# Attention's first unit computed inside the projection, and where buffers lie in a 128-byte line

## The chip, the cores and the metric

The kernel runs on the 8 NeuronCores of one Trainium2 chip as one program without collectives. Each core computes 256 of the 2048 tokens of the result. A core has five engines that run side by side and wait for each other through semaphores: PE (TensorE: matmuls and transposes into PSUM), ACT (ScalarE), DVE (VectorE), POOL (GpSimd) and SP, which here issues every DMA. The metric is the device time of the slowest core in microseconds (us).

## The reference, cut to what matters

Two transformer blocks follow each other. The change touches the seam between the first block's input projection and its attention:

```python
h = rms_norm(x, mix_norm_g[i])
u = h @ w_in[i]                                   # 1024 -> 4096 columns
dq, dk, dv, bq, bk, bv, z = jnp.split(u, IN_SPLIT_IDX, axis=-1)
...
lam = (jnp.exp(jnp.sum(lambda_q1[i] * lambda_k1[i])) - jnp.exp(jnp.sum(lambda_q2[i] * lambda_k2[i])) + lam_init)
a = diff_attention(dq, dk, dv, lam, diff_slopes)  # softmax(q0 k0 - slope*dist) - lam * softmax(q1 k1 - slope*dist), times v
...
b = dilated_attention(bq, bk, bv, dil_slopes)
y = jnp.concatenate([a, b], axis=-1) * jax.nn.silu(z)
x = x + y @ w_out[i]
```

After it come a gated embedding and the second block (windowed attention), which the change does not edit.

## The kernel before, in words

All matmuls of the projections work in float32 split into a high and a low part: `three_passes` (lines 169 to 171) issues hi*hi, hi*lo and lo*hi for each product, so every matrix is kept as a `_hi` and a `_lo` tile. ACT makes the high part of a weight chunk (`make_w_hi`, L566), POOL or DVE the low part (`make_w_lo`, L513).

The program has phases, each ended by a barrier of all engines (L117 is where an engine leaves a phase):

1. `first_projection` (phase "p"). The 4096 columns of `w_in` are worked off in eight groups of 512 columns, in the order `IN_GROUPS`: v0, k0, q0, k1, q1, v1, z0, z1. The list `UNITS` of this function holds (group, token tiles); k and v need all 16 token tiles, q and z only the core's own 3. The last two entries are z0 and z1, with three tiles each. A group goes through four steps (weight chunks of 256 rows each), and in each step PE does for each tile two times three matmuls of 512 columns. A tile's sums lie in one of five PSUM banks `acc`; two more banks, `n_turn`, are used for turning k and q and are idle once q is done. Of z, ACT only applies Silu (`keep_gate`, L608). The chunks are numbered; chunk 31, the last, belongs to step 3 of z1. ACT makes its high part after the three gates of z0, POOL then its low part. SP has written k, q and v to DRAM and, during v1 and z0, reads back what attention needs first (`load_for_attention`): k and q of block 0, the lambda vectors, the distances `dist`, v of block 0.
2. `attention` (phase "d"). 24 units: 8 blocks of heads times 3 query tiles; the first 12 are differential. A differential unit m runs so: PE writes the scores of four chunks of 512 keys for two sub-heads s = 0, 1 (`scores`, L1283: six matmuls to a chunk, of 64 rows each); DVE adds the distances, keeps the result in `e` and finds the row's top (`bias_and_top`, L1227: two for each chunk, eight for each unit); ACT takes exp of each sub-head over 2048 keys (`exp`, L1123); DVE makes the ratio and mixes the two softmaxes (`weigh`, L1235 to L1242); PE transposes the mix (`transposes`, L1296, four turns in two pairs); ACT moves it to SBUF (`move`, L1133); PE multiplies it with v (`values`, L1311). The order on each engine is written out by loops. DVE does `bias_and_top(m + 2)` and then `weigh(m + 1)`, PE puts the scores of unit m + 2 between values and transposes of unit m. Before these loops get going, all scores of units 0 and 1 are done first, and with unit 0 and 1 DVE does the lambda factor (`lambda_sums`, L1201; `lambda_of_exps`, L1207 and L1209; its exponential is L1160 on ACT).
3. `merge_and_project` and `window_and_project`: the residual, the gate, the second block. Their matmuls too go through `three_passes`; the tiles `h2_hi`, `h_hi` and `h_lo` hold the high and low parts of the residual or of what is multiplied next.

`Arena` is one large SBUF buffer of 32 places of 4 KB per partition, which all phases use for different tiles. `Blocks` (called `ready`) holds what the projection hands to attention. Tiles outside the arena are put one behind the other in the order of the calls of `ph.sb`, so that a tile more in `Blocks` pushes all later ones up.

Of the kernel before, what the change touches and what calls it, by code (L numbers as in the profile page):

```python
# [213 lines left out]
def first_projection(nc, c, a, arena, ready, k_parts, q_parts, v_rows, z1):  # L214
# [18 lines left out]
    TOTAL_CHUNKS = STEPS * len(IN_GROUPS)  # L233
    SLABS = [(0, 1), (1, 2), (2, 4), (4, 6), (6, 8)]
# [36 lines left out]
    with Phase(nc, "p") as ph:  # L271
        h_hi, h_lo = arena.at(0, "h_hi", [P, NT, KT, P], F32R), arena.at(NT, "h_lo", [P, NT, KT, P], F32R)
        w_raw = ph.sb("w_raw", [P, RAWS, 2, BANK])
# [54 lines left out]
        n_stored = ph.sems("n_stored", TURNED)  # L328
        v_staged = ph.sem("v_staged")
# [204 lines left out]
        def _(act):  # L534
            def square_x(i):
                if i >= len(SLABS):
                    act.wait_ge(gained, i - len(SLABS) + 1)
                elif i:
                    act.wait_ge(h_lo_made, i + 1)
                act.activation(x_flat(i) if i else rows[:, 0], x_flat(i), ACT.Square).then_inc(squared, 1)  # L540
# [86 lines left out]
            for u in range(len(UNITS)):  # L627
                for i in range(len(tiles_of(u))):
# [28 lines left out]
        def _(dve):  # L657
            def put_gain_in(i):
# [111 lines left out]
            for u in range(len(UNITS)):  # L770
# [15 lines left out]
                for j in jobs_of(u):  # L786
                    make_n_lo(j)

        @block.tensor
        def _(pe):  # L790
# [54 lines left out]

            for u, (g, tiles) in enumerate(UNITS):
                for step in range(STEPS):
# [5 lines left out]
                    for i, t in enumerate(tiles):  # L853
# [27 lines left out]
class Blocks:  # L881


    def __init__(self, ph, arena, a, k_parts, q_parts, v_rows):
# [8 lines left out]
        self.sub_loaded = ph.sem("sub_loaded")  # L893
        self.k_loaded = ph.sems("k_loaded", 2)
# [33 lines left out]
def attention(nc, c, a, arena, ready, ring, p_in, p_parts, x_in, ab, z1, score):  # L928
# [66 lines left out]
    with Phase(nc, "d") as ph:  # L995
        k, q, v, dist = ready.k, ready.q, ready.v, ready.dist
        lam_in, sub_gain, lam_loaded, sub_loaded = ready.lam_in, ready.sub_gain, ready.lam_loaded, ready.sub_loaded
# [3 lines left out]
        e = [arena.at(4 * i, f"e{i}", [P, 2, S]) for i in range(2)] + [e_last]  # L1001
# [4 lines left out]
        neg_top = ph.sb("neg_top", [P, 2, 2, S // BANK])  # L1006
        sums = ph.sb("sums", [P, 4, 2])
        totals = ph.sb("totals", [P, 4, 2])
        inv = ph.sb("inv", [P, 4, 2])
        ratio = ph.sb("ratio", [P, 2])  # L1010
        lam = ph.sb("lam", [P, 8])
# [4 lines left out]
        lam_step = ph.sem("lam_step")  # L1016
        lam_exped = ph.sem("lam_exped")
        scored = ph.sem("scored")
        score_read = ph.sem("score_read")
        exped = ph.sem("exped")  # L1020
        counted = ph.sem("counted")
        inverted = ph.sem("inverted")
        weighed = ph.sem("weighed")
        mixed = ph.sem("mixed")
# [92 lines left out]
        def _(act):  # L1117
# [40 lines left out]
            def lambda_exps():  # L1158
                act.wait_ge(lam_step, 2)
                act.activation(lam[:, 2:4], lam[:, 0:2], ACT.Exp).then_inc(lam_exped, 1)  # L1160

# [10 lines left out]
            for m in range(-1, UNITS):  # L1172
                if m + 1 < UNITS:
                    exp(m + 1, 0)
                    exp(m + 1, 1)
                if m < 0:
                    lambda_exps()
                if m < 0:
                    continue
                for pair in pairs_of(m):  # L1180
# [3 lines left out]
                    move(2 * pair + 1)  # L1184
                if m == FIRST_SPLIT:
# [11 lines left out]
        def _(dve):  # L1197
            def lambda_sums():
                dve.wait_ge(lam_loaded, 64)
                for n in range(2):  # L1200
                    dve.tensor_tensor_reduce(lam_in[:, 2 * n], lam_in[:, 2 * n], lam_in[:, 2 * n + 1], 1.0, 0.0,  # L1201
                                             ALU.mult, ALU.add, lam[:, n:n + 1]).then_inc(lam_step, 1)

            def lambda_of_exps():

                dve.wait_ge(lam_exped, 1)
                dve.tensor_tensor(lam[:, 4:5], lam[:, 3:4], lam[:, 2:3], ALU.subtract).then_inc(lam_step, 1)  # L1207
                dve.wait_ge(lam_step, 3)
# [1325 lines left out]
```

## Time and profile before

| | us |
|---|---|
| median of three runs | 894.23 (893.48, 894.23, 990.76) |
| profiled execution, its own time | 895.03 |
| span in that profile (slowest core, core 2) | 893.2 |
| spans of the eight cores | 888.7 to 893.2 |
| TensorE clock granted, mean over each core | 0.992 to 0.997 |

The profile is one execution; its rows are those of core 2. Times in it count from the span's start. The 1.8 us between span and time lie ahead of and behind the program's instructions. A row of the timeline gives the start, the length from the first start to the last end, the engine, the source line, the operation with out<-in, the number of instructions run together, and in brackets the idle time of that engine just before with what ended it.

### The profile page before, as it was taken

Reading aid. Unit: us, or ns where it says so; the run is one execution under the profiler, and the core shown is the slowest. Engines: PE = TensorE matmul, PEld = TensorE weight load, DVE = VectorE, ACT = ScalarE, POOL = GpSimd, SP = SyncE. Lnnn points to the kernel's source line nnn. Section 1 sums busy time; section 2 is a strip of 40 time slices with the busy share of each in tenths; the row PEclk is TensorE's granted clock in tenths of the full one; section 3 lists DMA queues with packets and bytes.
Section 4 is the critical chain, followed back from the end, with each engine's and each line's share of the span. In section 5 each row is a group of like instructions: output and inputs, shape, how many; then the busy total and the mean of one; then the engine's idle time right before and its main releaser. Section 6 shows DMA issues by size and latency. Waiting matters only on the chain. (4 is left out here: it accounts for less than half of the span.)

```text
span 893.2 us, 14057 instructions; the slowest of 8 cores (888.7 to 893.2 us)
## 1 busy us (share of the span) xinstructions
PE 854.8 (96%) x5350; PEld 720.5 (81%) x5350; DVE 472.7 (53%) x1018; ACT 428.4 (48%) x768; POOL 164.2 (18%) x157
## 2 busy tenths in 40 slices
PE   5999999999899999999978999999988999999997
PEld 4788888888688888888846888877667999999987
DVE  4676434443434442000059999788736659657842
ACT  4544432343422343113246777767756455546631
POOL 0111410024200142003411333321310212104100
PEclk9999999999999999999999999999999999999999
DMA  6476242246622275585543425555025344435301
GB/s 178 128 201 176 72 118 95 95 99 166 184 76 90 86 205 178 171 272 146 142 153 114 138 70 184 182 163 168 27 89 169 118 142 143 151 108 190 119 1 48
DMA packets 70418, 119.56 MB, mean 134 GB/s; under 512 B 6304, under 2 KB 49488, under 8 KB 67920
## 3 DMA queue, kind: packets, MB, share of 16 engines
q1 hardware_dynamic: 70352, 118.67, 44.0%
q8 instruction: 43, 0.70, 0.3%
q14 instruction: 23, 0.19, 0.1%
HBM read 89.27 MB, written 29.38 MB: 133 GB/s over the span
## 5 line engine op out<-in xcount | busy, mean ns | idle before, releaser
L169 PE MATMUL p_acc<-p_w_hi,h_hi 128*128 128x512 f32 x608 | 242.3, 399 | 12.6 <-DVE p_w_lo L679 9.0
L171 PE MATMUL p_acc<-p_w_hi,h_lo 128*128 128x512 f32 x608 | 237.9, 391 | 0.0
L170 PE MATMUL p_acc<-p_w_lo,h_hi 128*128 128x512 f32 x608 | 237.5, 391 | 0.0
L169 PEld LDWEIGHTS p_acc<-p_w_hi,h_hi 128*128 128x128 f32 x608 | 114.9, 189 | 36.5 <-DVE p_w_lo L679 9.0
L171 PEld LDWEIGHTS p_acc<-p_w_hi,h_lo 128*128 128x128 f32 x608 | 114.7, 189 | 24.7
L170 PEld LDWEIGHTS p_acc<-p_w_lo,h_hi 128*128 128x128 f32 x608 | 114.9, 189 | 22.0
L513 POOL TENSOR_TENSOR p_w_lo<-p_w_raw,p_w_hi 128x1024 fp32r<-128x1024 f32 x27 | 64.5, 2393 | 275.9 <-ACT p_w_hi L566 275.9
L1133 ACT ACTIVATE d_w_t<-d_turn 128x384 f32<-128x384 f32 (+1 forms) x120 | 61.9, 541 | 53.6 <-PE d_turn L1296 53.6
L1227 DVE CUSTOM_DVE_ANT_0 e<-l_banks,dist 128x512 f32<-128x512 f32 x32 | 20.8, 687 | 109.1 <-PE l_banks L1283 108.8
L1283 PE MATMUL l_banks<-k,q 64*128 64x512 f32 (+2 forms) x504 | 70.3, 396 | 7.2 <-DVE d_neg_top L1227 6.0
L1403 DVE TENSOR_TENSOR w_lo<-w_raw,w_hi 128x1024 fp32r<-128x1024 f32 x44 | 53.5, 1220 | 22.7 <-ACT w_hi L1398 22.7
L749 DVE SCALAR_TENSOR_TENSOR p_n_parts<-p_n_turn,p_g_tab,p_n_parts 128x256 fp32r<-128x256 f32 (+1 forms) x60 | 23.8, 443 | 77.1 <-ACT p_n_parts L592 77.1
L1283 PEld LDWEIGHTS l_banks<-k,q 64*128 64x128 f32 x504 | 41.6, 184 | 25.3 <-DVE d_neg_top L1227 11.3
L602 ACT ACTIVATE p_v_stage<-p_acc,p_inv 128x512 f32<-128x512 f32 x32 | 21.2, 685 | 82.7 <-PE p_acc L171 59.7
L1227 DVE CUSTOM_DVE_ANT_0 e<-l_banks,dist,d_neg_top 128x512 f32<-128x512 f32 (+2 forms) x80 | 50.5, 682 | 15.8 <-PE l_banks L1283 15.8
L566 ACT ACTIVATE p_w_hi<-p_w_raw 128x1024 fp32r<-128x1024 f32 x31 | 32.8, 1058 | 39.9 <-DMA p_w_raw<-in_w_in 29.7
L1311 PEld LDWEIGHTS d_out<-v,d_w_t 128*128 128x128 f32 x384 | 44.7, 191 | 8.3 <-issue 4.0
L1398 ACT ACTIVATE w_hi<-w_raw 128x1024 fp32r<-128x1024 f32 x46 | 47.8, 1049 | 4.2 <-DMA w_raw<-in_w_rest 4.2
L592 ACT ACTIVATE p_n_parts<-p_n_turn,p_g_tab 128x256 fp32r<-128x256 f32 (+1 forms) x60 | 23.0, 442 | 55.4 <-PE p_n_turn L801 55.4
L1311 PE MATMUL d_out<-v,d_w_t 128*128 128x128 f32 x384 | 49.2, 281 | 0.0
L169 PE MATMUL l_banks<-k_h_hi,w_hi 128*128 128x384 f32 (+1 forms) x144 | 46.0, 320 | 0.2 <-DVE k_h_lo L1789 0.2
L170 PE MATMUL l_banks<-k_h_lo,w_hi 128*128 128x384 f32 (+1 forms) x144 | 44.9, 311 | 0.0
(225 smaller groups left out, 1548.8 us busy)
## 6 DMA issues: line engine op xcount, KB each, us to landing
w_raw<-in_w_rest SPq DMA_DIRECT2D x46, 512.0 KB, 4.5
k<-k_parts SPq DMA_DIRECT2D x16, 1024.0 KB, 10.7
p_w_raw<-in_w_in SPq DMA_DIRECT2D x31, 512.0 KB, 5.3
k_parts<-p_n_parts SPq DMA_DIRECT2D x44, 256.0 KB, 2.8
v_rows<-p_v_stage SPq DMA_DIRECT2D x32, 256.0 KB, 3.2
v<-v_rows SPq DMA_DIRECT2D x8, 1024.0 KB, 8.1
k_z<-in_x_columns SPq DMA_DIRECT2D x12, 512.0 KB, 5.8
k_parts<-last_parts SPq DMA_DIRECT2D x20, 256.0 KB, 2.9
```

What stands on the lines that cost most here:

```text
L169: pe.matmul(out, left[0], right[0], start=first, stop=False)
L170: pe.matmul(out, left[0], right[1], start=False, stop=False)
L171: return pe.matmul(out, left[1], right[0], start=False, stop=last)
L513: return eng.tensor_tensor(w_lo[:, n % CHUNKS], w_raw[:, n % RAWS], w_hi[:, n % CHUNKS].bitcast(F32), ALU.subtract)
L566: act.activation(w_hi[:, n % CHUNKS], w_raw[:, n % RAWS], ACT.Copy).then_inc(w_hi_made, 1)
L749: dve.scalar_tensor_tensor(out=part_of(j, 1)[:, at], in0=n_turn[:, j % 2, at], scalar=gain_of(j, blk), in1=part_of(j, 0)[:, at].bitcast(F3 ...
L1133: act.activation(w_t[:, n % W_SLOTS, 0:len(places)].rearrange("p b n -> p (b n)"), turn[:, n % 2, 0:len(places) * P], ACT.Copy).then_inc(m ...
L1227: dve.tensor_tensor_reduce(e[m % E_RING][:, s, place:place + n], score[:, 2 * (no % 2) + s, 0:n], dist[:, t, place:place + n], slope(m, s) ...
L1283: mm = pe.matmul(score[:, 2 * (no % 2) + s, 0:n], q[head_rows(s), blk % 2, q_part, t * P:(t + 1) * P], k[blk % 2][head_rows(s), k_part, fi ...
L1311: mm = pe.matmul(out[:, m % 2, 0:VW], w_t[:, n % W_SLOTS, b], v[blk % 2][:, tiles[place]], start=(place == 0), stop=(place + 1 == len(tiles)))
L1398: act.activation(self.hi[n // 2 % self.SLOTS][:, self.half(n)], self.raw[:, n % self.RAWS], ACT.Copy)\
L1403: eng.tensor_tensor(self.lo[n // 2 % self.SLOTS][:, self.half(n)], self.raw[:, n % self.RAWS], self.hi[n // 2 % self.SLOTS][:, self.half(n ...
```

## The change

Attention's unit 0 (scores, distances, exp, mixing) and the lambda factor are moved out of the attention phase and into the projection's group z0. Its transposes, moves and values stay in attention.

- PE: after tile 1 of each of z0's four steps it issues one chunk of unit 0's scores into `n_turn` (`early_scores`).
- DVE: `lambda_sums`, eight `early_bias_and_top`, `lambda_of_exps`, `early_weigh`. It has no other work in z0 and z1.
- ACT: `exp_early`, two exps and the small one for lambda, behind z0's three gates and ahead of the high part of chunk 31.
- SP and POOL keep their order.
- In attention, the loops start one unit later. Unit 1's and 2's scores are put between unit 0's transposes, and unit 1's two exps come behind pairs of moves.
- `e` 0 now lies at places 4 to 7 of the arena (tiles of `h_hi` that only k and v read, done by then), `e` 1 at places 0 to 3.
- `neg_top`, `sums`, `inv`, `ratio` and `lam` move to `Blocks`. They take 64 + 4 x 32 = 192 bytes per partition, so every tile that is allocated later moves up by 192 bytes, one and a half lines of 128 bytes. In phase "p" a pad of 64 bytes (`half_line`) makes it 256 bytes, two whole lines: the projection's weight tiles keep their place within a line (they start 64 bytes into one, as the arena's tiles do). The later phases have no pad: `h2_hi`, `h_hi`, `h_lo`, `k2`, `v2`, `count`, `e_last` and `w_t` started 64 bytes into a line and now start with one.

```diff
 # first_projection
+        ph.sb("half_line", [P, 16])
 # ACT
+            def exp_early():
+                for s in range(2):
+                    act.wait_ge(ready.score_read, 2 * EARLY_CHUNKS - 1 + s)
+                    row = ready.e[:, s]
+                    act.activation(row, row, ACT.Exp, bias=ready.neg_top[:, 0, s, EARLY_CHUNKS - 1:EARLY_CHUNKS], scale=-1.0,
+                                   accum_out=ready.sums[:, 0, s:s + 1]).then_inc(ready.exped, 1)
+                act.wait_ge(lam_step, 2)
+                act.activation(ready.lam[:, 2:4], ready.lam[:, 0:2], ACT.Exp).then_inc(lam_exped, 1)
...
                         keep_gate(u, i)
+                if u == FIRST_Z:
+                    exp_early()
                 for n in step_conversions(u - 1)[2:] if u else []:
                     make_w_hi(n)
 # DVE
                 for j in jobs_of(u):
                     make_n_lo(j)
+                if u == FIRST_Z:
+                    lambda_sums()
+                    for chunk in range(EARLY_CHUNKS):
+                        early_bias_and_top(chunk)
+                    lambda_of_exps()
+                    early_weigh()
 # PE
+            def early_scores(chunk):
+                if chunk == 0:
+                    pe.wait_ge(ready.k_loaded[0], 32)
+                    pe.wait_ge(ready.q_loaded[0], 32)
+                    pe.wait_ge(n_lo_made, pieces_until[-1])
+                else:
+                    pe.wait_ge(ready.score_read, 2 * chunk)
+                for n_pass, (q_part, k_part) in enumerate(((0, 0), (0, 1), (1, 0))):
+                    for s in range(2):
...
+                mm.then_inc(ready.scored, 1)
...
                         if step == STEPS - 1:
                             mm.then_inc(acc_full, 1)
+                        if u == FIRST_Z and i == 1:
+                            early_scores(step)
 # Blocks
+        self.e = arena.at(4, "e0", [P, 2, S])
+        self.neg_top = ph.sb("neg_top", [P, 2, 2, S // BANK])
+        self.sums = ph.sb("sums", [P, 4, 2])
+        self.inv = ph.sb("inv_sums", [P, 4, 2])
+        self.ratio = ph.sb("ratio", [P, 2])
+        self.lam = ph.sb("lam", [P, 8])
 # attention: ACT
-            for m in range(-1, UNITS):
-                if m + 1 < UNITS:
+            for m in range(UNITS):
+                if 1 <= m and m + 1 < UNITS:
                     exp(m + 1, 0)
                     exp(m + 1, 1)
...
                     move(2 * pair + 1)
+                    if m == 0:
+                        exp(1, pair)
 # attention: DVE
-            for m in range(-2, UNITS):
+            for m in range(-1, UNITS):
...
-                if 0 <= m + 1 < UNITS:
+                if 1 <= m + 1 < UNITS:
                     weigh(m + 1)
 # attention: PE
-            for m in range(-2, 0):
-                for chunk in range(len(chunks_of(m + 2))):
-                    scores(m + 2, chunk)
-            for m in range(UNITS):
+            for pair in pairs_of(0):
+                scores(pair + 1, 0)
+                scores(pair + 1, 1)
+                transposes(2 * pair)
+                scores(pair + 1, 2)
+                transposes(2 * pair + 1)
+                scores(pair + 1, 3)
+            for m in range(1, UNITS):
```

The order on PE at the start of attention, before. Here k0 and k1 are the keys of blocks 0 and 1, e0 and e1 the mixed softmaxes of units 0 and 1, and d_out takes the values:

```order
L171 MATMUL p_acc<-p_w_hi,h_lo_98 128x512
L117 UNCONDITIONAL_BRANCH
L1270 UNCONDITIONAL_BRANCH
L1283 MATMUL l_banks<-k0_49,q_54 128x512 x60
L1296 MATMUL d_turn<-k_ident,e0_4147 128x128 x8
L1283 MATMUL l_banks<-k0_49,q_54 128x512 x12
L1296 MATMUL d_turn<-k_ident,e0_4147 128x128 x8
L1283 MATMUL l_banks<-k1_50,q_54 128x512 x12
L1311 MATMUL d_out<-v0_51,d_w_t 128x128 x8
L1296 MATMUL d_turn<-k_ident,e1_4148 128x128 x8
```

And with the change, at the same place (lines are 63 higher in this phase):

```order
L171 MATMUL p_acc<-p_w_hi,h_lo_99 128x512
L117 UNCONDITIONAL_BRANCH
L1333 UNCONDITIONAL_BRANCH
L1346 MATMUL l_banks<-k0_49,q_54 128x512 x12
L1359 MATMUL d_turn<-k_ident,e0_56 128x128 x4
L1346 MATMUL l_banks<-k0_49,q_54 128x512 x6
L1359 MATMUL d_turn<-k_ident,e0_56 128x128 x4
L1346 MATMUL l_banks<-k0_49,q_54 128x512 x18
L1346 MATMUL l_banks<-k1_50,q_54 128x512 x12
L1374 MATMUL d_out<-v0_51,d_w_t 128x128 x8
L1359 MATMUL d_turn<-k_ident,e1_4222 128x128 x8
```

Sixty score matmuls stood ahead of the first transposes; now twelve do, and unit 0's transposes lie among the scores of units 1 and 2. From the first values on the order is the same.

The order on ACT from the last weight chunks of the projection into attention, before. k_z1 is the gate z, p_w_hi a chunk's high part, e0 and e1 the rows that exp works on, d_w_t where transposed weights go:

```order
L608 ACT_TABLE_LOAD
L608 ACTIVATE k_z1<-p_acc,p_inv 128x512 x3
L566 ACTIVATE p_w_hi<-p_w_raw 128x1024
L608 ACTIVATE k_z1<-p_acc,p_inv 128x512 x3
L117 UNCONDITIONAL_BRANCH
L1116 UNCONDITIONAL_BRANCH
L1123 ACT_TABLE_LOAD
L1123 ACTIVATE e0_4147,d_sums<-e0_4147,d_neg_top 128x2048 x2
L1160 ACTIVATE d_lam<-d_lam 128x2
L1123 ACTIVATE e1_4148,d_sums<-e1_4148,d_neg_top 128x2048 x2
L1133 ACTIVATE d_w_t<-d_turn 128x512 x4
```

With the change, in the same stretch without the two branches:

```order
L623 ACTIVATE k_z1<-p_acc,p_inv 128x512 x3
L545 ACT_TABLE_LOAD
L545 ACTIVATE e0_56,k_sums<-e0_56,k_neg_top 128x2048 x2
L548 ACTIVATE k_lam<-k_lam 128x2
L581 ACTIVATE p_w_hi<-p_w_raw 128x1024
L623 ACT_TABLE_LOAD
...
L1220 ACTIVATE d_w_t<-d_turn 128x512 x2
L1210 ACT_TABLE_LOAD
L1210 ACTIVATE e1_4222,k_sums<-e1_4222,k_neg_top 128x2048
L1220 ACTIVATE d_w_t<-d_turn 128x512 x2
L1210 ACTIVATE e1_4222,k_sums<-e1_4222,k_neg_top 128x2048
```

The two exps of unit 0, a table load and the small exp now stand between z0's gates and the last chunk's high part, with a second table load behind; unit 1's second exp stands behind all four moves.

## Rows read from the trace of the kernel before

**Rows 1.** Windows: us, then busy us (count) of PE, PEld, DVE, ACT, POOL; PEclk, DMA.

```profile
455.40:477.70 22.30, 15.83 (x110) 9.58 (x107) 22.03 (x63) 13.14 (x17) 3.61 (x3) 1.00 0.57 183
500.00:520.00 20.00, 20.00 (x165) 17.00 (x165) 18.48 (x47) 13.97 (x24) 5.62 (x8) 1.00 0.55 179
```

**Rows 2.** Timeline of PE, end of z1 and start of attention.

```profile
452.55 0.39 PE L170 MATMUL p_acc<-p_w_lo,h_hi 128*128 128x512 f32 x1
452.78 0.39 PE L171 MATMUL p_acc<-p_w_hi,h_lo 128*128 128x512 f32 x1
454.35 1.63 PE L1283 MATMUL l_banks<-k,q 64*128 64x512 f32 x12 [1.19 <-PEq L117]
456.82 0.97 PE L1283 MATMUL l_banks<-k,q 64*128 64x512 f32 x6 [0.84 <-DVE d_neg_top L1227]
...
479.06 0.96 PE L1283 MATMUL l_banks<-k,q 64*128 64x512 f32 x6 [0.30 <-DVE d_neg_top L1227]
```

**Rows 3.** Timeline of DVE, start of attention.

```profile
455.46 0.69 DVE L1227 CUSTOM_DVE_ANT_0 e<-l_banks,dist 128x512 f32<-128x512 f32 x1 [108.78 <-PE l_banks L1283]
...
461.00 0.69 DVE L1227 CUSTOM_DVE_ANT_0 e<-l_banks,dist 128x512 f32<-128x512 f32 x1
...
466.25 0.16 DVE L1207 TENSOR_TENSOR d_lam<-d_lam 128x1 f32<-128x1 f32 x1
...
466.63 0.17 DVE L1235 RECIPROCAL d_inv<-d_sums 128x2 f32<-128x2 f32 x1
...
467.14 2.48 DVE L1242 SCALAR_TENSOR_TENSOR e<-e,d_ratio 128x1024 f32<-128x1024 f32 x2
469.54 0.68 DVE L1227 CUSTOM_DVE_ANT_0 d_e_last<-l_banks,dist 128x512 f32<-128x512 f32 x1
...
477.70 0.69 DVE L1227 CUSTOM_DVE_ANT_0 e<-l_banks,dist 128x512 f32<-128x512 f32 x1
```

**Rows 4.** Timeline of PE in the steady part of differential attention.

```profile
506.37 1.67 PE L1283 MATMUL l_banks<-k,q 64*128 64x512 f32 x12
507.97 2.05 PE L1311 MATMUL d_out<-v,d_w_t 128*128 128x128 f32 x16
509.86 1.04 PE L1296 MATMUL d_turn<-k_ident,e 128*128 128x128 f32 x8
```

**Rows 5.** Timeline of ACT, z0 and start of attention.

```profile
433.64 1.28 ACT L608 ACT_TABLE_LOAD   x1
...
436.88 0.69 ACT L608 ACTIVATE k_z<-p_acc,p_inv 128x512 f32<-128x512 f32 x1 [0.67 <-PE p_acc L171]
437.54 1.06 ACT L566 ACTIVATE p_w_hi<-p_w_raw 128x1024 fp32r<-128x1024 f32 x1
...
460.16 2.01 ACT L1123 ACTIVATE e<-e,d_neg_top 128x2048 f32<-128x2048 f32 x1 [4.71 <-DVE d_neg_top L1227]
...
464.15 0.19 ACT L1160 ACTIVATE d_lam<-d_lam 128x2 f32<-128x2 f32 x1
...
469.69 1.06 ACT L1133 ACTIVATE d_w_t<-d_turn 128x512 f32<-128x512 f32 x2
```

**Rows 6.** Timeline of POOL's low part of chunk 31, then of DVE and POOL in dilated attention.

```profile
438.68 2.40 POOL L513 TENSOR_TENSOR p_w_lo<-p_w_raw,p_w_hi 128x1024 fp32r<-128x1024 f32 x1 [2.58 <-ACT p_w_hi L566]
...
579.73 2.94 POOL L1093 TENSOR_SCALAR k_ab<-k_ab,d_a_squares 128x128 f32<-128x128 f32 x1
...
580.79 1.49 DVE L1250 CUSTOM_DVE_ANT_0 e<-e,d_count 128x1280 f32<-128x1280 f32 x1
```

**Rows 7.** Timeline of SP: the issue of the last operand that unit 0's scores and reads need.

```profile
389.00 1.40 SPq L923 DMA_DIRECT2D dist<-in_dist  x3
```

**Rows 8.** Groups by line: passes that stream moved tiles, busy us and mean ns.

```profile
L169 PE MATMUL l_banks<-k_h_hi,w_hi 128*128 128x384 f32 (+1 forms) x144 | 46.0, 320 | 0.2 <-DVE k_h_lo L1789 0.2
L169 PE MATMUL l_banks<-h_hi,w_hi 128*128 128x384 f32 x64 | 22.0, 343 | 0.0
L169 PE MATMUL w_acc<-k_h_hi,w_hi 128*128 128x256 f32 x64 | 19.3, 301 | 0.0
```

More of the change, by code:

```diff
@@ L233, in first_projection @@
     TOTAL_CHUNKS = STEPS * len(IN_GROUPS)
+    FIRST_Z = FIRST_UNIT[min(g for g, (kind, _) in enumerate(IN_GROUPS) if kind == "z")]
+    EARLY_CHUNKS = S // BANK
     SLABS = [(0, 1), (1, 2), (2, 4), (4, 6), (6, 8)]
@@ L328, in first_projection @@
         n_stored = ph.sems("n_stored", TURNED)
+        lam_step = ph.sem("lam_step")
+        lam_exped = ph.sem("lam_exped")
         v_staged = ph.sem("v_staged")
@@ new lines, in early_weigh @@
+            def early_weigh():
+                dve.wait_ge(ready.exped, 2)
+                dve.reciprocal(ready.inv[:, 0], ready.sums[:, 0]).then_inc(ready.inverted, 1)
+                dve.wait_ge(ready.inverted, 1)
+                dve.tensor_scalar(ready.ratio[:, 0:1], ready.sums[:, 0, 0:1], ready.inv[:, 0, 1:2], ready.lam[:, 5:6],
+                                  ALU.mult, ALU.mult).then_inc(ready.weighed, 1)
+                dve.wait_ge(ready.weighed, 1)
+                for half in range(2):
+                    at = slice(half * S // 2, (half + 1) * S // 2)
+                    dve.scalar_tensor_tensor(out=ready.e[:, 0, at], in0=ready.e[:, 1, at], scalar=ready.ratio[:, 0:1],
+                                             in1=ready.e[:, 0, at], op0=ALU.mult, op1=ALU.add).then_inc(ready.mixed, 1)
@@ L844, in first_tiles @@
                             mm.then_inc(acc_full, 1)
+            def early_scores(chunk):
[6 more added lines that the diff above has]
+                for n_pass, (q_part, k_part) in enumerate(((0, 0), (0, 1), (1, 0))):
+                    for s in range(2):
+                        rows_of = slice(s * HD, (s + 1) * HD)
+                        mm = pe.matmul(n_turn[:, s], ready.q[rows_of, 0, q_part, 0:P],
+                                       ready.k[0][rows_of, k_part, chunk * BANK:(chunk + 1) * BANK],
+                                       start=(n_pass == 0), stop=(n_pass == 2))
+                mm.then_inc(ready.scored, 1)
             for u, (g, tiles) in enumerate(UNITS):
@@ L1000, in attention @@
         e_last = ph.sb("e_last", [P, 2, S])
-        e = [arena.at(4 * i, f"e{i}", [P, 2, S]) for i in range(2)] + [e_last]
+        e = [ready.e, arena.at(0, "e1", [P, 2, S]), e_last]
         w_t = ph.sb("w_t", [P, W_SLOTS, BANK // P, P])
@@ L1197, in _ @@
         def _(dve):
[L1198 to L1208, printed above, removed]
-                dve.tensor_scalar(lam[:, 5:6], lam[:, 4:5], -LAM_INIT, None, ALU.add).then_inc(lam_step, 1)
-                dve.wait_ge(lam_step, 4)
             def bias_and_top(m, chunk, s):
```

60 lines of the change are left out of this document (35 added, 25 removed).

## The prediction

> **What bounds the kernel now.** I read windows first, around the place where the projection ends and attention begins; there the reader is to see two regimes. From 455.4 to 477.7 DVE is busy 22.03 of 22.30 us and PE only 15.83: DVE bounds. From 500 to 520 PE is busy all 20.00 us and DVE 18.48: PE bounds [rows 1]. The clock is at its upper level (PEclk 1.00) in both.
>
> The timelines say why. PE's last matmul of z1 starts at 452.78; after the barrier it starts the scores of unit 0 at 454.35 and then stops again and again for DVE, 0.84 us at first, for the last time that the rows show at 479.06 [rows 2]. DVE starts at 455.46 and runs without a break: unit 0's eight reads and the lambda sums to 461.00, unit 1's eight reads to 466.25 (5.25 us), the lambda factor to 466.63, unit 0's weighing to 469.54 (2.91 us), unit 2's reads, unit 1's weighing, and at 477.70 unit 3's first read [rows 3]. From unit 3 on PE has values and transposes to do between scores and becomes the bound. So the time is set by how late DVE reaches unit 3's first read. Whatever is taken out of DVE's stretch from 455.46 to 477.70 moves all that follows forward, and whatever is put on PE in the projection moves all back.
>
> **Part 1: what leaves the seam.** Unit 0's reads and the lambda sums: 461.00 - 455.46 = 5.54 us. The rest of lambda and unit 0's weighing: 469.54 - 466.25 = 3.29 us [rows 3]. Together 8.83 us off DVE's stretch. The barrier and the first scores stay, since unit 1's first chunk now takes unit 0's place.
>
> **Part 2: what PE gets in the projection.** Four groups of six score matmuls, among z0's. PE has no gap there, so all of it counts, and it can't be a gain. Twelve such matmuls take 507.97 - 506.37 = 1.60 us in the PE-bound part [rows 4], six therefore 0.80. Lower end: the six run as three pairs of 64 rows, and a pair streams 512 columns, no faster than one matmul of 512 columns, 452.78 - 452.55 = 0.23 us [rows 2], so 0.68. Upper end: a lone group, first start to last end, 0.97 [rows 2]. Four groups: 3.2 us, ends 2.7 and 3.9.
>
> PE waits for nothing new in z0: the last operand, the distances, is issued at 389.00 [rows 7], 30 us ahead of where it is needed: z0 starts near 420.5 (z1's end, near 453.1, less 2 x 72 matmuls of 0.2267). Between two groups lie 18 matmuls, 4.1 us; DVE, idle there for 108.78 us until 455.46, needs two reads of 0.69 [rows 3]. If that cover were gone, each group would wait by what is missing.
>
> **Part 3: the last weight chunk.** ACT's new work stands ahead of chunk 31's high part; behind it queue POOL's low part and PE's step 3 of z1. Call z0's end on PE E (436.84 before: the last gate starts at 436.88). ACT is free at E + 0.70; table load 1.28 to 1.30, two exps 464.15 - 460.16 = 3.99, the small exp 0.19: E + 6.2. High part 1.06 [rows 5]; POOL starts at 438.68 - 437.54 = 1.14 after it began, so E + 7.35, and takes 2.40 [rows 6]: E + 9.75. PE needs it after three steps, 54 x 0.2267 = 12.24: E + 12.24. Cover 2.5 us.
>
> DVE's weighing begins at about E + 6.25 too, and its two mixing instructions follow 467.14 - 466.25 = 0.89 later, at E + 7.14, for 2.4 us [rows 3]. They read two SBUF rows, and so does POOL's low part. In dilated attention a POOL instruction that began at 579.73 ended at 582.67, only after the second of DVE's two-operand instructions, 580.79 to 582.28 [rows 6]. If POOL is held up behind both mixes: start E + 9.55, end E + 11.95. Cover 0.3 us. I take 0, ends 0 (no earlier start of step 3 is possible) and 2.5 (what a second hold-up of that size would cost). The Silu table's second load and z1's first gate, which comes only 13.6 us after E, do not meet.
>
> The Trainium skill, in "SBUF — State Buffer", section "Who interferes with whom", says that a DVE instruction with two SBUF inputs and a POOL instruction that reads SBUF exclude each other, and that the one issued first holds the other off. By it the low part is late if the first mix starts ahead of it, which by the clock above it does by 0.2 us; the sum stays the same, since the cover just holds, and it is one of the two ways into rival (a).
>
> **Part 4: the new order at the start of attention.** Let t be DVE's first read there. Sixteen reads take 2 x 5.25 = 10.5 us. PE's new transposes, 1.04 us for eight [rows 4], go between scores and still leave it ahead of DVE. But unit 1's second exp now stands behind the fourth move, this behind the fourth turn, this behind unit 2's third chunk of scores, and this behind unit 2's first two reads, t + 6.5. So: transposes of the third turn until t + 6.6, scores 0.80, turn 0.5, move 0.53 (two in 1.06 [rows 5]) with about 0.2 for hand-overs: t + 8.65; exp 2.0 and its sum 0.1: t + 10.75, and with a semaphore about 10.9. DVE is free at t + 10.5. Late by 0.4; ends 0 and 2.0 (a whole exp, if the move is late by as much). Then 2.91 for unit 1's weighing: unit 3's first read at t + 13.8.
>
> **Part 5: half a line.** In the projection the pads make two whole lines, so nothing differs there. Behind it the residual's tiles lie half a line further. Rows of before show them at one place only, so the cost is bounded. A matmul of 512 columns takes 226.7 ns (mean from start to start over z0 and z1; two starts, 0.23 us apart, stand in [rows 2]), where 512 columns at 2.4 GHz are 213.3: 13.3 ns are not columns. If the place decides these, the moved operand could lose them or pay them again. Passes that stream a moved tile: three times 144, two times 64 (of `h2` only the high part moves), three times 64 [rows 8]: 752. Times 13.3 ns: 10.0 us, either way. The nearest row is of the projection, where weights and stationary tiles lie as the moved tiles did; it shows no dependence on place, so I take 0 and keep both ends.
>
> The Trainium skill's "TensorE: Matmul & The Clock Gate", section "Wait — 56ns, not 53.3ns?", gives back-to-back warm matmuls N / 2.4 GHz plus about 2.5 ns. The row here shows 13.3, not 2.5. By the page's figure 10.8 ns could be recovered in each of 752 passes, 8.1 us, an estimate; no run so far shows that the place does it.
>
> **The sum.** -8.83 + 3.2 + 0 + 0.4 + 0 = -5.2 us. Check on PE alone: from its first score to 479.06 (unit 3's third chunk) PE took 24.7 us before [rows 2], with 14 groups of scores. With the change t is 458.66 and the same point comes at 458.66 + 13.8 + 1.3 = 473.8, 16.2 us after PE's start at 457.55, with ten groups and the same transposes and values. The four groups are 3.2 us, so PE is idle 24.7 - 16.2 - 3.2 = 5.3 us less. What follows is PE's unbroken work; k, q and v of the next blocks are requested by progress, not by time, so they come earlier too. The profiled execution took 895.03: 889.8. The runs' median, 894.23, lies 0.8 below it: 889.0 us.
>
> **Rivals.**
> (a) The seam opens less: chunk 31 arrives late (part 3, +1 to +2.5), or unit 1's second exp is a whole exp late (part 4, +1.6 more). For it: covers of 0.3 and 0 us. Against: every hold-up in the sum is taken from a row. It gives 890 to 892; I price it 891.
> (b) The half line pays: the moved passes lose their 13.3 ns. For it: 13.3 ns beyond the columns are there to be lost. Against: it may be the load of new weights for each matmul. Full price 889.0 - 10.0 = 879.0; a third of it 885.7.
> (c) The half line costs: in merging and in the window phase each of the 752 passes is slower, since streamed tile and weights, so far in the same half, now lie in different ones. The seam's 5.2 us are eaten at 5.2 / 752 = 6.9 ns for each pass; at 13.3 ns it is 889.0 + 10.0 = 899.0, slower than before. For it: the projection, left as it was, has both in one half. Against: no row shows any operand slowed by place.
> (d) The gain is given back, because attention later waits for a transfer: 894. Against it: PE is busy 20.00 of 20.00 us at 500 to 520 [rows 1].
>
> **How the numbers follow.** Forecast 0.60, (a) 0.14, (b) 0.14, (c) 0.08, (d) 0.04. The forecast's own range: PE's groups from 2.7 to 3.9 and the exp give -5.7 to -4.1, with about 1 us between runs 887.5 to 891. For 8 in 10 I add (a) and the weaker half of (b): 883.0 to 892.5. Left out are (c), (d) and the strong half of (b), less than 2 in 10. A measurement of this kernel can tell about 2% from no change, 18 us. None of the priced cases reaches that: faster 0.02, within 0.96, slower 0.02, for what I have not seen.
>
> **What would show it.** In the changed profile: the z0 window about 3.2 us longer with the score groups in it; no gap ahead of z1's last step; DVE's first read of attention near 458.7, unit 1's weighing about 11 us after it, unit 3's first read near 472.5; PE idle for DVE between the barrier and that point about 5 us less. Matmuls of 384 and 256 columns keeping the same mean would confirm part 5. The prediction is wrong if PE waits for `p_w_lo` in z1, if unit 1's weighing starts later than 12 us after the first read, or if the phases behind attention change in length.

## The result, and the profile after

The changed kernel took 889.81 us (median of 8 runs, 887.26 to 908.93), the kernel before, beside it on the same chip, 895.16: ratio 0.9944, 95% interval 0.9931 to 0.9957. Of the 894.23 us that the forecast started from the ratio makes 889.2; forecast were 889.0. The time is right; two terms of the sum are not, and that they cancel is luck.

Some executions fall into a slower state, in which cores of one die show a lower granted clock: medians of runs are over all executions, ratios over the undisturbed ones, phases are medians over a run's undisturbed cores (all eight; in three experiments six), and four kernels of the experiments have phases but no ratio. The lengths of the phases are worked out from the starts of matmuls in the traces. Here and later "z0 and z1" runs from z0's first matmul to the start of z1's last.

| phase, us | before | after | difference |
|---|---|---|---|
| projection ahead of z0 | 406.9 | 407.4 | +0.4 (406.8 to 408.0 among runs of this layout) |
| z0 and z1 | 32.41 | 36.89 | +4.48 |
| barrier, to attention's first score | 1.57 | 1.42 | -0.15 |
| differential attention | 124.41 | 115.72 | -8.69 |
| dilated attention | 85.62 | 85.63 | 0 |
| merging | 137.8 | 138.2 | +0.4 (136.2 to 140.0 among cores) |
| window phase | 84.65 | 83.11 | -1.54 |

The windows of the changed kernel (columns as in [rows 1]): the new start of attention, the stretch of the same numbers as before, and the steady part.

```profile
457.50:473.00 15.50, 14.02 (x99) 9.39 (x100) 13.93 (x37) 11.04 (x12) 4.41 (x4) 1.00 0.90 272
455.40:477.70 22.30, 18.79 (x129) 12.49 (x129) 18.63 (x51) 13.88 (x17) 4.41 (x4) 1.00 0.82 264
500.00:520.00 20.00, 20.00 (x165) 16.87 (x166) 18.06 (x46) 15.57 (x26) 6.66 (x10) 1.00 0.48 168
```

Where PE was busy 15.83 of 22.30 us [rows 1] it is now busy 18.79; the steady part is as it was. DVE's timeline answers [rows 3]:

```profile
447.36 4.62 DVE L716 SCALAR_TENSOR_TENSOR e<-e,k_ratio 128x1024 f32<-128x1024 f32 x2
458.67 0.69 DVE L1294 CUSTOM_DVE_ANT_0 e<-l_banks,dist 128x512 f32<-128x512 f32 x1 [6.69 <-PE l_banks L1346]
...
469.75 0.17 DVE L1302 RECIPROCAL k_inv_sums<-k_sums 128x2 f32<-128x2 f32 x1 [0.28 <-ACT e L1210]
...
472.66 0.68 DVE L1294 CUSTOM_DVE_ANT_0 e<-l_banks,dist 128x512 f32<-128x512 f32 x1
```

Unit 0 is weighed at 447.36, while PE is still in z1. The first read of attention is at 458.67 (predicted 458.66), unit 1's weighing starts 11.08 us later (10.9) after a wait of 0.28 for ACT's second exponential (0.4), and unit 3's first read is at 472.66 (472.5). That the first read agrees to 0.01 us is luck. The profile before is of core 2 and this one of core 0, which comes to z0 1.11 us earlier; their first matmuls of z0, before and after:

```profile
420.37 0.39 PE L169 MATMUL p_acc<-p_w_hi,h_hi 128*128 128x512 f32 x1
```

```profile
419.26 0.39 PE L169 MATMUL p_acc<-p_w_hi,h_hi 128*128 128x512 f32 x1
```

From there to the first read it took 35.1 us before; 38.3 were forecast, and 39.4 are measured, on every core. The steps behind the first read don't hang on this. PE's timeline answers [rows 2]: it starts at 457.57 and its last waits for DVE are the two of unit 3.

```profile
457.57 1.65 PE L1346 MATMUL l_banks<-k,q 64*128 64x512 f32 x12 [1.04 <-PEq L117]
...
474.01 0.97 PE L1346 MATMUL l_banks<-k,q 64*128 64x512 f32 x6 [0.68 <-DVE k_neg_top L1294]
475.36 0.97 PE L1346 MATMUL l_banks<-k,q 64*128 64x512 f32 x6 [0.38 <-DVE k_neg_top L1294]
```

From the first score to 474.01 (unit 3's third chunk, 473.8 predicted) it takes 16.4 us, 16.2 predicted. The price is in z0. One early score group on PE:

```profile
421.75 0.39 PE L171 MATMUL p_acc<-p_w_hi,h_lo 128*128 128x512 f32 x1
422.07 0.97 PE L924 MATMUL p_n_turn<-k,q 64*128 64x512 f32 x6
422.96 0.50 PE L169 MATMUL p_acc<-p_w_hi,h_hi 128*128 128x512 f32 x1
423.30 0.40 PE L170 MATMUL p_acc<-p_w_lo,h_hi 128*128 128x512 f32 x1
423.54 0.39 PE L171 MATMUL p_acc<-p_w_hi,h_lo 128*128 128x512 f32 x1
```

From L171's start to the second start behind the group, L170's, is 1.55 us; two passes take 0.45. So a group costs 1.10 us, and four cost the 4.4 by which z0 and z1 grew. The last weight chunk, on ACT and POOL, answers [rows 5, 6]:

```profile
440.25 0.69 ACT L623 ACTIVATE k_z<-p_acc,p_inv 128x512 f32<-128x512 f32 x1 [1.79 <-PE p_acc L171]
...
446.33 1.04 ACT L581 ACTIVATE p_w_hi<-p_w_raw 128x1024 fp32r<-128x1024 f32 x1
```

```profile
447.45 3.44 POOL L518 TENSOR_TENSOR p_w_lo<-p_w_raw,p_w_hi 128x1024 fp32r<-128x1024 f32 x1 [12.19 <-ACT p_w_hi L581]
```

The low part takes 3.44 instead of 2.40 us and DVE's two mixes 4.62 instead of 2.48. It ends at 450.89; z1's last step starts at 456.14 - 17 x 0.2267 = 452.29, worked back from z1's last matmul, so 1.4 us of cover were left.

```profile
456.14 0.39 PE L171 MATMUL p_acc<-p_w_hi,h_lo 128*128 128x512 f32 x1
```

In the window phase and in merging, passes of 256 columns start closer together. PE in merging, the kernel before, then the changed one:

```profile
776.08 0.28 PE L170 MATMUL l_banks<-k_h_lo,w_hi 128*128 128x256 f32 x1
...
778.96 0.28 PE L170 MATMUL l_banks<-k_h_lo,w_hi 128*128 128x256 f32 x1
```

```profile
776.14 0.28 PE L170 MATMUL l_banks<-k_h_lo,w_hi 128*128 128x256 f32 x1
...
778.64 0.28 PE L171 MATMUL l_banks<-k_h_hi,w_lo 128*128 128x256 f32 x1
778.94 0.36 PE L169 MATMUL l_banks<-k_h_hi,w_hi 128*128 128x256 f32 x1
```

24 passes take 2.88 us before, 120.0 ns each; 22 take 2.50 after, 113.6 each. But before the next product PE now waits: 0.30 us from 778.64 to 778.94, where 0.11 would do. It waits for DVE to empty a PSUM bank (L1868), which stands on DVE behind the low part of the next weights (L1470):

```profile
777.24 1.23 DVE L1470 TENSOR_TENSOR w_lo<-w_raw,w_hi 128x1024 fp32r<-128x1024 f32 x1 [0.41 <-ACT w_hi L1465]
778.38 0.42 DVE L1868 SCALAR_TENSOR_TENSOR m_scaled<-l_banks,k_inv_all 128x256 f32<-128x256 f32 x1
...
781.37 0.42 DVE L1868 SCALAR_TENSOR_TENSOR m_scaled<-l_banks,k_inv_all 128x256 f32<-128x256 f32 x1
```

The low part is ready at 778.47, the bank is free at 778.80, and PE starts 0.15 us after that, as it does at all seven such borders on each of the eight cores. DVE and ACT come round once in 2.99 us, before as after; PE's 24 passes took 2.88 and would now take 2.73. So closer passes can give next to nothing here. Six borders of merging on this core have a gap of 0.29 to 0.31 us, one to four on the others, and nearly all the rest 0.20 to 0.22; before, no border on any core reached 0.20. The means of whole groups hide both, since the recorded length of a pass is not the distance of two starts; they answer [rows 8]:

```profile
L169 PE MATMUL l_banks<-k_h_hi,w_hi 128*128 128x384 f32 (+1 forms) x144 | 46.3, 321 | 0.7 <-DVE m_scaled L1868 0.5
```

```profile
L169 PE MATMUL w_acc<-k_h_hi,w_hi 128*128 128x256 f32 x64 | 19.0, 297 | 0.0
```

The +0.4 of merging in the table comes from the cores whose granted clock falls there for some passes: 137.8 to 138.1 us before, 138.1 to 140.0 after. On the cores where it keeps its upper level (two before, three after) merging takes 136.5 us before and 136.2 to 136.6 after.

### The profile page after: what moved, and what is told of

It is laid out like the page before. It is cut to its first block and busy times, and to the rows that moved or that the text cites. A ratio compares the mean times of both kernels' runs of the same rounds, so it can differ in the third digit from the quotient of the medians.

```text
span 888.9 us, 14059 instructions; the slowest of 8 cores (882.7 to 888.9 us)
## 1 busy us (share of the span) xinstructions
PE 854.3 (96%) x5350; PEld 719.3 (81%) x5350; DVE 475.5 (53%) x1018; ACT 431.6 (49%) x770; POOL 165.2 (19%) x157
## 5 line engine op out<-in xcount | busy, mean ns | idle before, releaser
L171 PE MATMUL p_acc<-p_w_hi,h_lo 128*128 128x512 f32 x608 | 237.9, 391 | 0.0
L170 PE MATMUL p_acc<-p_w_lo,h_hi 128*128 128x512 f32 x608 | 237.7, 391 | 0.0
L171 PEld LDWEIGHTS p_acc<-p_w_hi,h_lo 128*128 128x128 f32 x608 | 114.8, 189 | 24.4
L170 PEld LDWEIGHTS p_acc<-p_w_lo,h_hi 128*128 128x128 f32 x608 | 115.1, 189 | 22.4
L1346 PE MATMUL l_banks<-k,q 64*128 64x512 f32 (+2 forms) x480 | 66.9, 396 | 3.5 <-DVE k_neg_top L1294 2.3
L1470 DVE TENSOR_TENSOR w_lo<-w_raw,w_hi 128x1024 fp32r<-128x1024 f32 x44 | 53.6, 1221 | 21.6 <-ACT w_hi L1465 21.6
L617 ACT ACTIVATE p_v_stage<-p_acc,p_inv 128x512 f32<-128x512 f32 x32 | 21.3, 685 | 82.9 <-PE p_acc L171 68.4
L1294 DVE CUSTOM_DVE_ANT_0 e<-l_banks,dist,k_neg_top 128x512 f32<-128x512 f32 (+2 forms) x74 | 46.4, 676 | 15.8 <-PE l_banks L1346 15.8
L170 PE MATMUL l_banks<-k_h_lo,w_hi 128*128 128x384 f32 (+1 forms) x144 | 44.8, 311 | 0.0
L171 PE MATMUL l_banks<-k_h_hi,w_lo 128*128 128x384 f32 (+1 forms) x144 | 44.7, 310 | 0.0
```

Of the source, the lines that this page charges most:

```text
L170: pe.matmul(out, left[0], right[1], start=False, stop=False)
L171: return pe.matmul(out, left[1], right[0], start=False, stop=last)
L1294: dve.tensor_tensor_reduce(e[m % E_RING][:, s, place:place + n], score[:, 2 * (no % 2) + s, 0:n], dist[:, t, place:place + n], slope(m, s) ...
L1346: mm = pe.matmul(score[:, 2 * (no % 2) + s, 0:n], q[head_rows(s), blk % 2, q_part, t * P:(t + 1) * P], k[blk % 2][head_rows(s), k_part, fi ...
L1470: eng.tensor_tensor(self.lo[n // 2 % self.SLOTS][:, self.half(n)], self.raw[:, n % self.RAWS], self.hi[n // 2 % self.SLOTS][:, self.half(n ...
```

## The experiments

Two theories of the result. **A:** the seam alone gives less than forecast, because a score group costs 1.10 us and not 0.80, and the place of the later tiles pays the rest. **D:** the place pays nothing, and the shorter window phase comes with the earlier start of attention.

**The seam without the place.** The pad goes among the lasting tiles, so all tiles behind it stand 256 bytes further than before.

```diff
-        ph.sb("half_line", [P, 16])          # in first_projection
+        ph.sb("half_line", [P, 16])          # in Blocks, behind sub_gain
```

> The changed kernel with the pad among the lasting tiles instead of the projection's: the projection's weights stay where they were, and all later tiles go back to the middle of a line, where the kernel before has them. So the seam is changed and the place is not. Theory A (the window phase is 1.5 us shorter in the changed kernel because of the place of its operands): passes of 256 columns are back at 120.0 ns, the window phase is back at 84.6 us from 83.1, differential attention stays at 115.7, and the ratio to the kernel before is about 0.996. Theory D (the window phase is shorter because of something that the earlier start of attention brings): the window phase stays at 83.1 and the ratio at 0.994.

Ratio 0.9959 (0.9943 to 0.9974). Passes of 256 columns at 120 ns, window phase 84.66, z0 and z1 36.88, differential attention 115.71. D falls: the window phase's 1.5 us come from the place.

**The place without the seam.** The first kernel for this moves the projection's weights too, by 128 bytes against the residual:

```diff
+        ph.sb("half_line_kept", [P, 16])     # in Blocks of the kernel before
+        ph.sb("half_line", [P, 16])          # ahead of w_raw
```

> The kernel before with 64 bytes put among the lasting tiles and 64 ahead of the projection's weights: its seam is untouched, the projection's weights stay where they were, and the later tiles stand at the start of a line, as in the changed kernel. Theory A: passes of 256 columns at 113 to 118 ns, the window phase 83.1 us instead of 84.65, merging within 0.5 of its 137.8, differential attention unchanged at 124.4, ratio to the kernel before 0.998. Theory D: nothing moves, ratio 1.000.

Ratio 1.0088 (1.0074 to 1.0103), neither theory's. The projection ahead of z0 took 416.0 us and a pass 233 ns; the later tiles did not stand where the changed kernel has them either (window phase 83.7). With 48 floats in place of the 16 among the lasting tiles, every large tile has the address that it has in the changed kernel:

> The kernel before with 192 bytes among the lasting tiles and 64 ahead of the projection's weights: every large tile then has the very address that it has in the changed kernel, and the seam is the old one. So the place is changed alone (the earlier run for this moved the weights by 128 bytes against the residual, which undid the projection). Account by sums (the changed kernel is the old seam, the new seam and the place added up): ahead of z0 407, z0 and z1 32.4, differential attention 124.4 or 124.0, window phase 83.1 instead of 84.65, merging 0.4 longer, ratio to the kernel before 0.9985, within 0.0015. Rival (the place pays only together with the new seam): ratio 1.000 and the window phase at 84.6.

Ratio 0.9986 (0.9976 to 0.9997), projection 407.2, z0 and z1 32.41, window phase 83.11, merging 137.3. So the result splits into 0.9959 for the seam and 0.9986 for the place; together 0.9945, and 0.9944 was measured.

**What a score group costs.** Each group's six matmuls are issued twice:

```diff
-                for n_pass, (q_part, k_part) in enumerate(((0, 0), (0, 1), (1, 0))):
+                for n_pass, (q_part, k_part) in enumerate(((0, 0), (0, 1), (1, 0)) * 2):
...
-                                       start=(n_pass == 0), stop=(n_pass == 2))
+                                       start=(n_pass % 3 == 0), stop=(n_pass % 3 == 2))
```

> The changed kernel with every early score group issued twice over (twelve matmuls instead of six at each of the four places; the second six compute the same again). Theory S (1.10 us for a group is 0.68 for three pairs of 512 columns and 0.42 for going over to matmuls of 64 rows and back): each place costs 0.70 more, z0 and z1 take 36.9 + 2.8 = 39.7 us and the run is 2.8 us longer than the changed kernel, ratio to the kernel before 0.9975. Theory R (a 64-row matmul among 128-row ones simply takes 1.10 / 6 = 0.18 us): 4.4 us more, z0 and z1 41.3, ratio 0.9993.

z0 and z1 39.65: +2.76, or 0.69 for six more matmuls. Ratio 0.9979 (0.9970 to 0.9989). The matmuls cost what their columns cost; 0.41 of the 1.10 us is the step into them and out. PE there:

```profile
419.88 0.39 PE L171 MATMUL p_acc<-p_w_hi,h_lo 128*128 128x512 f32 x1
420.20 1.66 PE L924 MATMUL p_n_turn<-k,q 64*128 64x512 f32 x12
421.79 0.50 PE L169 MATMUL p_acc<-p_w_hi,h_hi 128*128 128x512 f32 x1
422.13 0.40 PE L170 MATMUL p_acc<-p_w_lo,h_hi 128*128 128x512 f32 x1
```

By the same reckoning twelve take 2.25 - 0.45 = 1.80 us. Then half the steps should be saved by two groups of twelve, with the second chunk in two free banks of `acc`:

```diff
-                        if u == FIRST_Z and i == 1:
-                            early_scores(step)
+                        if u == FIRST_Z and i == 1 and step in (1, 2):
+                            early_scores(2 * step - 2)
+                            early_scores(2 * step - 1)
```

> The changed kernel with its four early score groups issued as two of twelve matmuls, the second chunk of each in two of the projection's PSUM banks that are free at that time. Theory S (going over to 64-row matmuls and back costs 0.40 us each time): two of four such turns go, z0 and z1 take 36.9 - 0.8 = 36.1 us, the run is 0.8 us shorter than the changed kernel, ratio to the kernel before 0.9935. Theory R (the cost is in the matmuls themselves): 36.9 us and a ratio of 0.994, no change. A run over 37 would mean that PE waits for the reads of the first two chunks.

z0 and z1 36.03, 0.86 less; nothing else moved. The last kernel of the study holds the same edit and has a ratio.

**The distance of the operands.** The pad taken away, and nothing else:

> The changed kernel without the 64-byte pad of the projection, so that its weights and every later tile start at the beginning of a 128-byte line; all else as changed. Theory A (the place of an operand matters only to passes of 256 columns, which in the changed kernel went from 120 to 113 to 118 ns from start to start, while 512 columns stayed at 226.7): the projection keeps its lengths, 407.3 us ahead of z0 and 36.9 for z0 and z1, and the ratio to the kernel before stays 0.994. Theory B (any moved operand gains by standing at the start of a line): the 608 x 3 passes of the projection lose some 6.7 ns each, 12 us, ratio 0.981. Theory C (weights and residual in the same half cost the projection time, as the pad suggests): z0 and z1 longer than 36.9 and the ratio above 0.996.

Ratio 1.0048 (1.0035 to 1.0061): theory C. The projection takes 417.0 us ahead of z0. Nine passes there and nine in the changed kernel, by their starts on PE:

```profile
442.64 0.40 PE L171 MATMUL p_acc<-p_w_hi,h_lo 128*128 128x512 f32 x1
...
444.74 0.39 PE L171 MATMUL p_acc<-p_w_hi,h_lo 128*128 128x512 f32 x1
```

```profile
442.77 0.39 PE L169 MATMUL p_acc<-p_w_hi,h_hi 128*128 128x512 f32 x1
...
444.81 0.39 PE L169 MATMUL p_acc<-p_w_hi,h_hi 128*128 128x512 f32 x1
```

2.10 us against 2.04, 233 ns a pass against 227; 6.2 ns (by the means) on 1824 passes are 11 us. Three more places were tried with other pads (`half_line` and one among the lasting tiles; 48 and 48 floats, 16 and 8, 16 and 56):

> The changed kernel with other pads: the projection's weights at byte 0 of a 256-byte line, 64 ahead of the residual's parts (which stand at byte 192), and the later tiles at byte 64, 128 from the streamed weights of the ring (also at 192). Runs so far: weights at 192 226.7 ns a pass and 407.3 us ahead of z0, at 128 233 and 417.0, at 64 232 and 416.0. Theory P (only the same place modulo 256 bytes gives 226.7; any other costs about 5 ns a pass): 231 to 234 ns, 416 to 417 us ahead of z0, ratio near 1.005. Theory Q (the place sets a loss of its own, and some distance loses less than 226.7 - 213.3 = 13.3 ns): below 226 ns at one of the three distances of this series, up to 12 us less. For the later tiles: at 192 120 ns for 256 columns, at 128 113 to 118, at 0 117 to 118; by theory P in its mirror image any distance but 0 gives 113 to 118 here, and a window phase of 83 to 84 us.

> The changed kernel with other pads: the projection's weights at byte 224 of a 256-byte line, 32 behind the residual's parts, and the later tiles at byte 160, 32 ahead of the ring's weights. Theory P: 231 to 234 ns a pass, 416 to 417 us ahead of z0, ratio near 1.005. Theory Q: another value, below 226 at one of the three distances. If only the half of a 128-byte line counted, both would stand in the upper half as in the changed kernel, 226.7 ns and 407.3 us. Later tiles: 113 to 118 ns for 256 columns by theory P, 120 if the half line alone counts.

> The changed kernel with other pads: the projection's weights at byte 160 of a 256-byte line, 32 ahead of the residual's parts, and the later tiles at byte 96, 96 ahead of the ring's weights. Theory P: 231 to 234 ns a pass, 416 to 417 us ahead of z0, ratio near 1.005. Theory Q: another value, below 226 at one of the three distances. Later tiles: 113 to 118 ns for 256 columns, window phase 83 to 84 us.

The distance is the first byte of the streamed operand less that of the stationary one, modulo 256. The passes of 512 columns stream weights past the residual. Of the 648 passes of 256 columns, 384 stream the residual past the ring's weights and 264 the weights past the residual; a run in which the first kind stands at 192 has the second at 64. The means are from start to start, gaps left out, over the same cores as the phases. The length of the window phase stands at the distance of the first kind.

| distance | 512 columns, ns | ahead of z0, us | 256 columns, residual streamed, ns | 256 columns, weights streamed, ns | window phase, us |
|---|---|---|---|---|---|
| 0 | 227.0 to 227.6 | 406.8 to 408.0 | 119.5 | 119.6 | 84.65 |
| 32 | 233.3 | 416.8 | | 116.8 | |
| 64 | 229.2 | 410.3 | 117.5 | 117.2 to 117.7 | 83.7 |
| 96 | | | | 119.9 | |
| 128 | 232.9 | 416.0 | 118.5 | 118.6 | 84.3 |
| 160 | | | 118.1 | | 84.2 |
| 192 | 233.3 | 417.0 | 114.6 to 115.1 | 116.0 | 82.9 to 83.1 |
| 224 | 233.1 | 416.4 | 118.2 | | 83.8 |

For 512 columns theory P holds at every distance but 64, where a pass takes 229.2 ns and not 231 to 234; no distance is better than 0, so the smaller loss that Q hoped for was not found. For 256 columns 0 and 96 are the worst and 192 is the best. P's mirror image falls, since at 128 and 160 the window phase gains only 0.4 to 0.5 us. Where both kinds of 256 columns were seen at one distance they agree within 1.4 ns, with the roles of the tiles exchanged: it is the streamed operand's place against the stationary one's that counts. The half of a 128-byte line is not what counts: at distance 32 in the second run both stand in the upper half, and the projection pays in full. Last, everything moved by 64 bytes together:

```diff
+        ph.sb("arena_pad", [P, 16])
         ph.sb("arena", [P, self.PLACES, D])
```

> The changed kernel with 64 bytes ahead of all large tiles, so that residual, weights, ring and later tiles all stand 64 bytes further and keep their distances to one another. Theory E (the distance between the streamed and the stationary operand decides): 226.7 ns in the projection, 407.3 us ahead of z0, window phase 83.1, ratio to the kernel before 0.994, all as in the changed kernel. Theory F (the place of the weights by itself decides): the weights now stand at byte 0 of a 256-byte line, where the run with the weights alone moved there took 229 ns and 410.3 us ahead of z0; the same here, ratio 0.998.

Ratio 0.9941 (0.9925 to 0.9958), 408.0 us ahead of z0, window phase 83.12, passes of 512 columns at 227.6 ns where F had 229: theory E, the distance decides. The common place has a small share at most, 0.6 ns a pass.

**The last weight chunk.** Its high part goes ahead of unit 0's exponentials:

```diff
+                for n in step_conversions(u - 1)[2:] if u else []:
+                    make_w_hi(n)
                 if u == FIRST_Z:
                     exp_early()
-                for n in step_conversions(u - 1)[2:] if u else []:
-                    make_w_hi(n)
```

> The changed kernel with the high part of the last weight chunk made ahead of unit 0's exponentials. The low part on GpSimd then begins some 5 us earlier, ends before DVE's two mixing instructions start, and these take 2.5 us instead of 4.62. My account (the low part was ready 1.6 us ahead of z1's last step, so its hold-up cost nothing): z0 and z1 36.9 us, differential attention 115.7, ratio 0.994, no change. Rival (the hold-up delays z1's last step by something that the gaps do not show): z0 and z1 0.5 us or more shorter.

DVE and POOL in this run:

```profile
447.05 2.48 DVE L716 SCALAR_TENSOR_TENSOR e<-e,k_ratio 128x1024 f32<-128x1024 f32 x2
```

```profile
440.71 2.40 POOL L518 TENSOR_TENSOR p_w_lo<-p_w_raw,p_w_hi 128x1024 fp32r<-128x1024 f32 x1 [6.44 <-ACT p_w_hi L581]
```

Apart, both take their plain time; z0 and z1 36.88, ratio 0.9937 (0.9920 to 0.9954). The hold-up was real and hidden.

**The wait for the second exponential.** On the kernel with two groups of twelve:

```diff
+                    if m == 0 and pair == 1:
+                        exp(1, 0)
+                        exp(1, 1)
                     move(2 * pair)
...
-                    if m == 0:
-                        exp(1, pair)
```

> The kernel with two score groups of twelve, and in attention both exponentials of unit 1 ahead of the third and fourth move instead of around them. My account of the wait ahead of unit 1's weighing (its second exponential stands behind the fourth move, 0.28 us late): the weighing starts as soon as DVE has read unit 2, 10.8 instead of 11.08 us after the first read, differential attention 115.4 instead of 115.7; with z0 and z1 at 36.0 the run is 1.1 us shorter than the changed kernel, ratio 0.993. Rival (the moves come 2 us later and hold up PE's next transposes or values): differential attention 116 or more.

DVE in this run:

```profile
456.11 0.69 DVE L1303 CUSTOM_DVE_ANT_0 e<-l_banks,dist 128x512 f32<-128x512 f32 x1 [6.69 <-PE l_banks L1355]
...
466.82 0.16 DVE L1311 RECIPROCAL k_inv_sums<-k_sums 128x2 f32<-128x2 f32 x1
```

The weighing starts 10.71 us after the first read, with no wait, and differential attention takes 115.37. Ratio 0.9922 (0.9909 to 0.9935), 886.65 us, 7.0 under the kernel before: the best version of the study.

## Why the prediction was right, and where not

- **Bound and parts 1 and 4** held as worked out: counted from DVE's first read, the weighing and unit 3's first read lie within 0.2 us of the forecast (11.08 for 10.9, 13.99 for 13.8), and differential attention is 8.7 us shorter where -8.83 + 0.4 = -8.4 was said. The clock time of the first read agreed by luck. The second exponential was late by 0.28, and the run with it moved ahead shows that it was this and what it cost (0.35).
- **Part 2 was mis-sized.** Four groups cost 4.48 us, not 3.2, and lie above the upper end of 3.9. The step that failed is the row chosen [rows 4]: twelve score matmuls of the steady part, halved. Alone among matmuls of 128 rows and 512 columns a group pays 0.69 us for its columns and 0.41 for the step in and out. The row, from the first score's start to that of the values, holds only half of that step (six pairs at 0.23 and 0.21 more make its 1.60; the rest lies in its neighbours' intervals) and spreads it over two groups, so 0.80 for one. The upper end was a lone group, but read from first start to last end, without the gaps on either side of it. Twice the matmuls (+0.69 each) and half the groups (-0.86) show the step from both sides.
- **Part 3** was right in its zero and in what it was bounded by: the cover was 1.4 us, between the 0.3 and 2.5. The hold-up came otherwise than priced. In the trace the low part takes 1.04 us more, about as long as the first mix (1.28); the second mix then takes 3.42 and ends 1.09 us after the low part. So the low part waited for one mix and held the other. The Trainium skill's "SBUF — State Buffer", section "Who interferes with whom", says that the one issued first holds the other off; the trace agrees if that is taken instruction by instruction.
- **Part 5 was wrong**, and by the prediction's own sign: a phase behind attention changed its length. The place was set at nothing because the projection "shows no dependence on place"; it had been seen at one place only. It is worth -1.25 us here (0.14% of 894.3, interval 0.3 to 2.1 us), within the bounds of 10.0. The bounds took it that every pass counts. Of 648 passes of 256 columns at 3.8 ns (119.6 to 115.8 over both kinds), 2.5 us, the window phase keeps 1.5; merging keeps at most 0.3, because DVE and ACT set the pace of its last products; passes of 384 columns keep their 173.6 ns on the cores at the upper clock. The 752 passes also left out the 264 that stream weights past a moved tile. The sentence that the pads change nothing in the projection is true because they add up to 256 bytes, not because they are whole lines of 128.
- No distance tried brings a pass near its columns: at best 113.6 - 106.7 = 6.9 ns over them for 256 columns, and 13.3 for 512. The Trainium skill's "TensorE: Matmul & The Clock Gate", section "Wait — 56ns, not 53.3ns?", gives back-to-back warm matmuls about 2.5 ns over their columns; these passes do not reach that.
- **The sum** came out at -5.0 us (0.9944 of 894.23) for -5.2 because part 2 missed by +1.3 and part 5 by -1.25. Of the rivals, (a) was right on size for the seam alone (0.9959 of 894.2 is 890.6) but named other causes, (b) happened at an eighth of its full price, (c) did not happen in this layout, though moving the projection's weights shows that a wrong distance eats the whole gain, and (d) did not happen: dilated attention keeps its 85.6 us.

## What to carry to other kernels

A few matmuls of another row count, set into a long run on a bound TensorE, cost their columns plus a step in and out; put as many together as buffers allow. Whatever is allocated between two large tiles changes their distance: compare the starts of like passes in the trace before and after, and where they differ, pad. A closer pass pays only where TensorE sets the pace. A row from another neighbourhood gives a size for an operation only with the neighbourhood's share in it.

## What the runs showed of the hardware

The spacing of matmuls depends on the distance of their two operands modulo 256 bytes, in opposite directions for 512 and 256 columns: from 0 to 192 it goes from 227 to 233 ns for the first and from 119.5 to 115 for the second. A full 256 bytes more change neither (227.0 ns in the changed kernel's projection, 119.5 with the pad moved). Passes of 384 columns took 173.6 ns at 0 and 175.7 at 128. Why the directions differ is open; for 512 columns 96 and 160 were not tried.

A group of six matmuls of 64 rows among passes of 128 rows costs 0.41 us over its own columns, and a group of twelve the same. That the row count makes this, and not the change of operands, no run separates.

Merging's length differs by some 2 us among the cores of one run, before and after. In the changed kernel core 0 idles 2.23 us for DVE at 674.86; soon after, 384-column passes start 0.32 us apart, which is 384 columns at 1.2 GHz, and the granted clock is at its lower level:

```profile
677.39 0.52 PE L171 MATMUL l_banks<-p_hi,w_lo 128*128 128x384 f32 x1
677.71 0.52 PE L169 MATMUL l_banks<-p_hi,w_hi 128*128 128x384 f32 x1
```

```profile
677.00:680.00 3.00, 3.00 (x11) 3.00 (x11) 1.23 (x1) 2.52 (x4) 0.00 (x0) 0.50 0.24 69
```

Core 2 idles nearly as long at the same place, keeps its upper level and is 2.2 us faster in this phase. What decides between them no run here shows.
